# Key phase and extras of a hybrid conv/MLA decoder layer: squares by TensorE, loads in another order, key rope weights on ScalarE and VectorE

### What is the reference?

```python
def rms_norm(t, g):
    t32 = t.astype(jnp.float32)
    out = t32 * lax.rsqrt(jnp.mean(t32 * t32, axis=-1, keepdims=True) + EPS) * g.astype(jnp.float32)
    return out.astype(t.dtype)
...
        mod = c @ w_ada[l] + b_ada[l]
        shift, scale, gate = jnp.split(mod, 3, axis=-1)
        h = rms_norm(x, g_pre[l]) * (1.0 + scale[:, None, :]) + shift[:, None, :]
        proj = h @ w_in[l]
        (a_v, a_b, a_c, a_z, q_lat, kv_lat, k_rope, b_z,
         gate_a, gate_b) = jnp.split(proj, SPLIT_POINTS, axis=-1)
        y_a = short_conv_branch(a_v, a_b, a_c, a_z, conv_w[l], w_conv_out[l])
        y_b = mla_branch(q_lat, kv_lat, k_rope, b_z, cos, sin,
                         g_q[l], w_uq[l], g_kv[l], w_ukv[l], w_mla_out[l])
        m = jax.nn.sigmoid(gate_a) * y_a + jax.nn.sigmoid(gate_b) * y_b
        o = m @ w_out[l]
        x = x + gate[:, None, :] * rms_norm(o, g_post[l])
```

### What does the change do?

Three things are changed, each small in code.

1. Key phase. The `own` tiles and their squares on ScalarE, and the sum of the halo's squares on VectorE, are gone. ScalarE squares the channel-major own tokens (`h_f`) for each of eight groups of channels, and `oss` sums them over the partitions in 24 matmuls with a one-column operand of ones. `oss` stands behind `kv` 7 (before: 9) and `orb` behind `kv` 9 (before: 11). The last loads of `wada` and x come in another order, with one block of x more in the fixed list, and SyncE's wait before the small position loads is for `oss`. The order of ScalarE's and VectorE's work in the phase follows.
2. The 64 rope columns of the key weights are split by ScalarE and VectorE behind the latent columns, instead of by three operations of GpSimd for each group.
3. Later stages. ScalarE does the extras of unit n-1 after it has prepared the tiles of unit n; `mean`, `root`, `newton` and `gain` hang one unit later or so; `SPILL_Z` stands three tiles later and `SPILL_B` is written in two parts, behind `uq` 3 and `uk` 1.

```diff
--- before.py
+++ after.py
@@ -89,8 +89,8 @@
 
 KEY_LOADS = [("ada", 0), ("kw", 0), ("xt", 0), ("ada", 1), ("xt", 1), ("ada", 2), ("xt", 2), ("ada", 3), ("xt", 3), ("kw", 1),
              ("ada", 4), ("xt", 4), ("ada", 5), ("xt", 5), ("ada", 6), ("ada", 7), ("xt", 6), ("xt", 7), ("xt", 8), ("xo", 0),
-             ("own", 0), ("own", 1), ("ada", 8), ("ada", 9), ("xt", 9), ("ada", 10), ("ada", 11), ("xt", 10), ("ada", 12),
-             ("ada", 13), ("xt", 11), ("ada", 14), ("ada", 15), ("xt", 12)]
+             ("ada", 8), ("ada", 9), ("xt", 9), ("ada", 10), ("ada", 11), ("xt", 10), ("ada", 12), ("xt", 11), ("ada", 13),
+             ("xt", 12), ("ada", 14), ("xt", 13), ("ada", 15)]
 
 KEY_PRODUCTS = []
 for _m in range(EARLY):
@@ -119,11 +119,9 @@
 def _plan():
     for b in range(SB):
         _unit("kv", b, ("xt", b))
-        if b == 8:
-            TILES.extend([("own", 0), ("own", 1)])
+        if b == 7:
+            _unit("oss", 0)
         if b == 9:
-            _unit("oss", 0)
-        if b == 11:
             _unit("orb", 0)
     w1 = 0
     for j in range(KQ):
@@ -157,22 +155,22 @@
                     for b in range(SB * (j - 1) // 7, SB * j // 7):
                         _extra("level", b)
             if kind == "zz":
-                if j == 0:
+                if j == 1:
                     _extra("mean", 0)
-                if j == 1:
                     _extra("root", 0)
-                if j == 2:
+                if j == 3:
                     _extra("newton", 0)
-                if j >= 2:
-                    for b in range(SB // 4 * 3 * (j - 2) // 6, SB // 4 * 3 * (j - 1) // 6):
+                if j >= 3:
+                    for b in (2 * (j - 3), 2 * (j - 3) + 1):
                         _extra("gain", b)
                 if j % 2:
                     _unit("qr", (j // 2 % 2, j // 4), ("qr", j // 4))
                 if j in (4, 6):
                     _unit("qrt", (j // 2 - 2, 0))
             if kind == "gb":
-                if j < 4:
-                    _extra("gain", SB - 4 + j)
+                if j < 5:
+                    for b in ((10, 11), (12,), (13,), (14,), (15,))[j]:
+                        _extra("gain", b)
                 if j in (0, 1):
                     _unit("qrt", (j, 1))
                 if j in (1, 3, 5):
@@ -200,8 +198,8 @@
 
 _plan()
 FIRST = len([u for u in UNITS if u[0] in ("kv", "oss", "orb")])
-SPILL_Z = ("w1", KQ + 7 * KD + 2)
-SPILL_B = ("uk", 0)
+SPILL_Z = ("w1", KQ + 7 * KD + 5)
+SPILL_B = {("uq", 3): range(0, 6), ("uk", 1): range(6, KD)}
 W_FINAL = len(W_TILES)
 for _j in range(KD):
     TILES.append(("gate", _j))
...
@@ -713,14 +705,12 @@
                         sp.wait_ge(gate_done, before[1] + 1)
                     elif before[0] == "stat":
                         sp.wait_ge(stat_done, before[1] + 1)
-                    elif before[0] == "own":
-                        sp.wait_ge(own_sq, before[1] + 1)
                     else:
                         sp.wait_ge(wlo, W_AT[before] + 1)
                 n = {"gate": 2 * KD + i}.get(kind, i)
                 sp.dma_start(raw_tile(s)[:, 0:tile_width(t)], source[kind][n]).then_inc(raw_in[RAW_PLACE[s]], 16)
 
-            source = {"gate": wada, "stat": xall, "own": xtok, "w1": w1, "xt": xt, "uq": uq, "qr": qr,
+            source = {"gate": wada, "stat": xall, "w1": w1, "xt": xt, "uq": uq, "qr": qr,
                       "uk": uk, "uv": uv, "mo": mo, "wo": wo}
 
             sp.dma_start(c_row[0:1, :], crow).then_inc(crow_in, 16)
@@ -734,8 +724,7 @@
                     sp.dma_start(h_f[:], xo).then_inc(xo_in, 16)
                 else:
                     load(TILE_AT[t])
-            sp.wait_ge(own_sq, TB)
-            sp.wait_ge(halo_sum, 1)
+            sp.wait_ge(p_full, unit("oss", 0) + 1)
             sp.dma_start(half_mask[:], hmask.to_broadcast([P, HALO])).then_inc(pos_in, 16)
             sp.dma_start(pos_i[:], pos).then_inc(pos_in, 16)
             sp.dma_start(inv_f[:], invf.to_broadcast([P, HALF])).then_inc(pos_in, 16)
@@ -751,10 +740,11 @@
                         wait_free(sp, unit("zz", j))
                     sp.dma_start(m_a_d.ap(), m_a[:]).then_inc(ma_out, 16)
                     sp.dma_start(zgate_d.ap(), zgate[:]).then_inc(zg_out, 16)
-                if t == SPILL_B:
-                    for j in range(KD):
+                if t in SPILL_B:
+                    for j in SPILL_B[t]:
                         wait_free(sp, unit("gb", j))
-                    sp.dma_start(gate_b_d.ap(), gate_b[:]).then_inc(gb_out, 16)
+                    part = slice(SPILL_B[t].start, SPILL_B[t].stop)
+                    sp.dma_start(gate_b_d.ap()[:, part, :], gate_b[:, part, :]).then_inc(gb_out, 16)
                 if t == ("gate", 0):
 
                     for n in range(N_UNITS - 8, N_UNITS):
...
@@ -842,17 +832,6 @@
                         ins = pool.tensor_tensor(ang[:], ang[:], part[:], ALU.add)
                 ins.then_inc(tab_step, 1)
 
-            def key_rope(k):
-
-                if k % HALF_K == 0:
-                    pool.wait_ge(kw_in[k // HALF_K], 16 * (KL + 1))
-                pool.wait_ge(col_step, k + 2)
-                pool.tensor_scalar(kw_rope[:, k, :], key_rope_weights(k), a_col[:, k:k + 1], None, ALU.mult).then_inc(kwr_step, 1)
-                pool.wait_ge(kwr_step, 3 * k + 1)
-                pool.tensor_copy(kw_hi[:, k, KV_LORA:KVW], kw_rope[:, k, :]).then_inc(kwr_step, 1)
-                pool.wait_ge(kwr_step, 3 * k + 2)
-                subtract(pool, kw_lo[:, k, KV_LORA:KVW], kw_rope[:, k, :], kw_hi[:, k, KV_LORA:KVW]).then_inc(kwr_step, 1)
-
             def rope_level(g):
 
                 blocks = slice(4 * g, 4 * g + 4)
@@ -894,8 +873,6 @@
                                              ALU.add)
                 ins.then_inc(key_turned, 1)
 
-            for k in range(KD):
-                key_rope(k)
             for step in range(TAB_STEPS):
                 if step >= 1:
                     pool.wait_ge(p_full, FIRST + step)
@@ -920,11 +897,6 @@
                     if i >= 1:
                         act.wait_ge(stat_done, i)
                     act.activation(junk_a[:], x, ACT.Square, accum_out=x_ss[:, i:i + 1]).then_inc(stat_done, 1)
-                elif kind == "own":
-                    x = tile_in(act, t)
-                    if i >= 1:
-                        act.wait_ge(own_sq, i)
-                    act.activation(junk_o[:], x, ACT.Square, accum_out=o_ss[:, i, 0:1]).then_inc(own_sq, 1)
                 elif t in W_AT:
                     j = W_AT[t]
                     x = tile_in(act, t)
@@ -937,6 +909,8 @@
                     act.wait_ge(kw_in[k // HALF_K], 16 * (KL + 1))
                 act.wait_ge(col_step, k + 2)
                 act.activation(by_latent(kw_hi[:, k, 0:KV_LORA]), key_weights(kw_raw, k), ACT.Identity,
+                               scale=a_col[:, k:k + 1])
+                act.activation(kw_hi[:, k, KV_LORA:KVW], key_rope_weights(k), ACT.Identity,
                                scale=a_col[:, k:k + 1]).then_inc(kw_up, 1)
 
             def take_latents(b):
@@ -959,24 +933,25 @@
             for k in range(EARLY, KD):
                 key_high(k)
             prepare(("xt", EARLY))
+            def own_squares(k):
+                act.wait_ge(xo_in, 16)
+                act.activation(squares[:, k, :], h_f[:, k, :], ACT.Square).then_inc(own_sq, 1)
+
             for b in range(SB):
                 take_latents(b)
-                if b + SLOTS < SB:
-                    prepare(("xt", b + SLOTS))
+                if b < 2 or 5 <= b < 12:
+                    prepare(("xt", {0: 7, 1: 8}.get(b, b + 4)))
                 if b in (2, 3):
-                    prepare(("own", b - 2))
-                if b == 3:
-                    act.wait_ge(xo_in, 16)
-                    act.wait_ge(own_sq, TB)
-                    act.activation(squares[:], h_f[:, :, EXT - P:EXT], ACT.Square).then_inc(halo_sq, 1)
-                if b == 6:
-                    act.wait_ge(ro_step, 2)
+                    for k in range(4 * (b - 2), 4 * (b - 1)):
+                        own_squares(k)
+                if b == 7:
+                    act.wait_ge(ro_step, 1)
                     act.activation(r_o[:, 1, :], r_o[:, 0, :], ACT.Sqrt).then_inc(ro_root, 1)
-                if b in (11, 13, 14):
-                    prepare(W_TILES[SB + {11: 0, 13: 1, 14: 2}[b]])
-                if b >= SB - 4:
-                    for k in (2 * (b - SB + 4), 2 * (b - SB + 4) + 1):
+                if b >= SB - 5 and b < SB - 1:
+                    for k in (2 * (b - SB + 5), 2 * (b - SB + 5) + 1):
                         h_high(k)
+                if b >= SB - 3:
+                    prepare(W_TILES[SB + b - SB + 3])
 
             def y_high(i):
                 act.wait_ge(y_ready, i + 1)
@@ -1009,6 +984,8 @@
                 while place <= stop_at(n):
                     prepare(TILES[place])
                     place += 1
```

(68 more changed lines are left out.)

### What does the profiler show before the change?

How to read it: one execution, slowest core, us unless ns; L and a number is a source line. 1 busy time by engine, 2 the same in 40 slices (tenths; PEclk the granted TensorE clock), 3 DMA queues, 4 the chain that set the end, 5 groups by cost and what they waited for, 6 DMA issues and landing times.

```text
span 585.0 us, 9224 instructions; the slowest of 8 cores (577.2 to 585.0 us)
## 1 busy us (share of the span) xinstructions
PE 513.2 (88%) x3496; PEld 485.6 (83%) x3496; DVE 364.9 (62%) x694; ACT 276.4 (47%) x544; POOL 74.7 (13%) x101
## 2 busy tenths in 40 slices
PE   2797739999999999997787599789999999979995
PEld 0697729999999999996787599678888889869974
DVE  3761628567976667576666586665467653478674
ACT  3343143545665558554543265643433334484452
POOL 2660000233233000058000300000000000000000
PEclk9999767888888888999979989899999999988998
DMA  8997543776587665273431844220023202144651
GB/s 231 327 317 233 136 163 106 225 277 209 167 283 242 220 224 172 88 235 102 139 109 68 257 151 153 87 111 0 2 73 109 72 2 101 59 163 146 217 145 72
DMA packets 25373, 90.59 MB, mean 155 GB/s; under 512 B 3313, under 2 KB 3697, under 8 KB 24434
## 3 DMA queue, kind: packets, MB, share of 16 engines
q1 hardware_dynamic: 25330, 90.01, 48.0%
HBM read 85.80 MB, written 4.19 MB: 154 GB/s over the span
## 4 chain that ended last, share of the span: by engine, by line
PE 60%; DVE 13%; DMA 11%; ACT 7%; issue 7%; SPq 2%; POOL 1%; DVEq 0%; ACTq 0%
PE psum L1624 18%; PE psum L1625 17%; PE psum L1626 17%; DMA ada_raw<-in_wada 4%; DMA raw<-in_xt 3%; DMA raw<-in_w 3%; PE psum L1758 2%; DVE w_lo L788 2%; ACT w_hi L932 2%; ACT f_hi L932 2%; PE psum L1742 1%; PE psum L1744 1%; DVE f_lo L788 1%; DVE lat L1318 1%; DMA raw<-in_uk 1%
## 5 line engine op out<-in xcount | busy, mean ns | idle before, releaser
L1624 PE MATMUL psum<-h_lo,w_hi 128*128 128x256 f32 (+1 forms) x472 | 145.0, 307 | 14.2 <-DVE w_lo L788 14.2
L1625 PE MATMUL psum<-h_hi,w_lo 128*128 128x256 f32 (+1 forms) x472 | 143.6, 304 | 0.0
L1626 PE MATMUL psum<-h_hi,w_hi 128*128 128x256 f32 (+1 forms) x472 | 143.5, 304 | 0.0
L1624 PEld LDWEIGHTS psum<-h_lo,w_hi 128*128 128x128 f32 x472 | 100.6, 213 | 15.5 <-issue 15.4
L788 DVE TENSOR_TENSOR w_lo<-raw,w_hi 128x1024 fp32r<-128x1024 f32 (+1 forms) x59 | 71.0, 1204 | 53.3 <-ACT w_hi L932 53.1
L1625 PEld LDWEIGHTS psum<-h_hi,w_lo 128*128 128x128 f32 x472 | 100.5, 213 | 0.1
L1626 PEld LDWEIGHTS psum<-h_hi,w_hi 128*128 128x128 f32 x472 | 100.1, 212 | 0.0
L932 ACT ACTIVATE w_hi<-raw 128x1024 fp32r<-128x1024 f32 (+1 forms) x59 | 61.1, 1036 | 61.2 <-DMA raw<-in_xt 19.7
L1478 DVE TENSOR_REDUCE row_max<-psum 128x1 f32<-128x512 f32 (+3 forms) x40 | 24.4, 611 | 43.5 <-PE psum L1744 28.7
L1102 ACT ACTIVATE pt_hi<-psum 128x512 fp32r<-128x512 f32 (+3 forms) x38 | 21.0, 554 | 52.3 <-PE psum L1758 52.3
L1624 PE MATMUL psum<-kn_lo,pt_hi 128*128 128x256 f32 x136 | 41.3, 304 | 1.8 <-DVE pt_lo L788 1.0
(11 more groups left out here) (268 smaller groups left out, 1261.6 us busy)
## 6 DMA issues: line engine op xcount, KB each, us to landing
raw<-in_w SPq DMA_DIRECT2D x45, 512.0 KB, 4.9
raw_b<-in_w SPq DMA_DIRECT2D x22, 512.0 KB, 5.0
ada_raw<-in_wada SPq DMA_DIRECT2D x16, 512.0 KB, 8.5
raw<-in_xt SPq DMA_DIRECT2D x16, 512.0 KB, 10.4
raw<-in_xall SPq DMA_DIRECT2D x10, 512.0 KB, 4.6
raw<-in_wada SPq DMA_DIRECT2D x8, 512.0 KB, 5.2
raw<-in_mo SPq DMA_DIRECT2D x8, 512.0 KB, 3.6
raw<-in_wo SPq DMA_DIRECT2D x8, 512.0 KB, 4.2
```

Source lines behind the costliest of these rows:

```text
L1624: pe.matmul(out_, a[0], b[1], start=start, stop=False)
L1625: pe.matmul(out_, a[1], b[0], start=False, stop=False)
L1626: return pe.matmul(out_, a[0], b[0], start=False, stop=stop)
```

### How fast was the old version?

| | before |
|---|---|
| time, median of 2 (lowest to highest) | 586.07 us (585.88 to 586.26) |
| profiled execution: its own time, its span | 586.62 us, 585.0 us |
| PE, DVE, ACT, POOL busy | 88%, 62%, 47%, 13% |
| chain that ended last | PE 60%, DVE 13%, DMA 11%, ACT 7%, issue 7% |
| HBM read, written | 85.80 MB, 4.19 MB |
| spans of the 8 cores | 577.2 to 585.0 us |
| mean granted clock of the cores | 0.910 to 0.926 |

### What was predicted before the run?

The prediction saw DMA loads bounding the key phase until 54 us, then TensorE starving on waits. Key phase 8 us, rope columns 0 to 1 and later stages 12 sum to 20; less 5 for clock, 586 - 15 = 571 us, range 563 to 581.

### Did it help?

Change in run time: -8.2%.

| | before | after |
|---|---|---|
| time | 586.07 us, median (583.97 to 589.97) | 538.24 to 539.95 us |
| ratio, 95% interval | | 0.9181 (0.9137 to 0.9225) |
| profiled execution: its own time, its span | 586.62 us, 585.0 us | 553.68 us, 551.9 us |
| chain that ended last, slowest core | PE 60%, DMA 11% | PE 73%, DMA 4% |
| clock of the cores, profiled execution | 0.910 to 0.926 | six at 0.974 to 0.983, two at 0.923 and 0.925 |

The kernel is 48 us faster. The ratio leaves out the executions of the changed kernel (9 of 14, at 551.72 to 555.5 us) in which one or more pairs of cores had a lower granted clock and took about 15 us longer, so that the plain median of the 12 timed ones is 552.88 us; every execution of the kernel before whose clocks were recorded has such a pair, and part of the ratio is just that.

A forecast was written before the change was run, and what follows sets the result against it.

The forecast's parts named there:

- The clock, the step that failed: TensorE's granted clock over the kernel: a TensorE that idles less may be granted less; 5 us given back.
- The stops of the key phase: Key phase, 54 to 92 us: of 16.5 us of TensorE's waits in two places, 14 us taken as removed.
- 2 us for half clock: Key phase: 2 us gained from time at half clock, beside the 14 us of waits removed.
- net 8 us: Key phase: net gain of 8 us, from waits and half clock removed, less 8 us for the squares' products.
- The price of the squares: Key phase, `oss`: 24 float32 products, 48 passes at 0.16 to 0.2 us, add 8 us to TensorE, on the path.
- The rope columns: Key phase: GpSimd's rope columns gate TensorE only briefly in a stretch that DMA fills; 0 to 1 us gained.
- The later stages: 240 to 400 us: of TensorE's 19.1 us of waits for weight low parts, 12 us taken as gained.
- The strongest way to a slower kernel: Key phase: `oss` waits for late squares, blocks key products, and reduced clock spreads later; 590 us, slower by over 2% 0.04.

### Why was the prediction wrong in size, and its clock in sign?

The forecast was 571 us, a gain of 15 us; it came to 48 us, below the range that ended at 563 us. The main cause of the measured outcome is that TensorE waits less: between two cores that both had the lower clock, 0.81 from 92 to 200 us, the span fell from 585.0 to 551.9 us, by 33.1 us, of which 13.3 us lie in the key phase and 18.2 us in the stages from `ya` to the first scores. The other 15 us of the 48 are the clock. Each of 18 executions of the kernel before had a pair of cores at a mean clock of 0.93 or lower (36 of 72 pairs); of the changed kernel 9 of 20 executions had none (19 of 80 pairs were lower), and the 48 us are taken from such executions. A core of the changed kernel without the lower clock ended at 534.7 us, 17.2 us earlier, 13.5 us of it in the stretch behind the key phase. Apart, the key phase's part took the kernel from 584.87 us to 560 to 562 us, without a pair at the lower clock, and the late part to 569 to 570 us, with such pairs in each execution.

**The clock, the step that failed.** The prediction held that a TensorE that idles less would be granted less, and gave back 5 us for it. It took 0.81 from 92 to 200 us as the price of full work, since the clock was 1.00 at 250 to 290 us where TensorE idled. The runs show the opposite sign: with 96 products added in the two stops of the kernel before, and nothing taken away, the clock from 92 to 200 us was 1.00 instead of 0.81, 828 matmuls were done instead of 752, and in four of five executions the whole took 574 to 580 us instead of 584.87 us. In the change a core that kept the lower clock lost nothing by it (the same stretch 0.6 us shorter), and one that had the higher clock gained 14.1 us there. The error was to explain a low clock by what TensorE did during it, without looking at what it did before: the kernel before had 0.57 at 58 to 62 us, in its first stop, 0.58 in the 4 us behind it, and 0.81 at 70 to 78 us, where TensorE was busy 5.16 of 8 us, just as in full work later. The step is the largest part of the difference: the two traces are 50.3 us apart for 15 forecast, and of the 35 us between, 19 us are the clock (5 given back, 14 not forecast), 9 the key phase and 8 the later stages. Against the core with the lower clock the difference is 18 us: 5 given back, 5 in the key phase, 6 in the later stages and 2 elsewhere.

It is not a strict rule: with the stops in place and only the late stages changed, four cores had 0.99 to 1.00 in that stretch and four 0.81, and the two kinds were 11.2 us apart there in one execution; and in the changed kernel's profile two cores had 0.81 there, though their TensorE had been busy without a break from 54 us on. Fewer stops made the lower clock rarer; how they act on it is open. The added products helped in no other way: cores at the higher clock ended at a median of 568.7 us in the kernel before and at 571.3 us with the products.

The Trainium skill, "TensorE: Matmul & The Clock Gate", in the part on the clock gate, names 13/16 (81.2%) as a peak-current limit that takes a whole die when three of its cores do dense work, and advises to budget with it for an all-core kernel. By that rule all cores would be as the two at 0.92 in the changed kernel's profile, which ended at 551.9 us instead of 534.7 us. The figure agrees with the 0.81 here, and all eight cores had it in the profiled execution of the kernel before. The rule does not hold throughout: two pairs of one die differed in one execution, and with the stops filled all eight cores had a mean clock of 0.971 to 0.980.

**The stops of the key phase: mechanism right, size short.** The prediction took 14 of 16.5 us of waits as removed, and 2 us for half clock, because block 13 would load without waiting for the sums and `orb` would stand two units earlier. That was the second stop; the first, 6.0 us, hung on VectorE's order and not on SyncE's loads, as block 9's low part stood behind the halo's sum, and it went with that sum. All of the idle time went: TensorE was busy 20.43 of 38 us from 54 to 92 us before, and 38.00 after, so 17.6 us. The clock's share in the phase was more than 2 us too. Rows of the kernel before that were not priced:

```profile
62.00:66.00 4.00, 4.00 (x18) 4.00 (x18) 3.24 (x8) 0.00 (x0) 0.00 (x0) 0.58 0.49 141
86.00:90.00 4.00, 2.99 (x13) 2.88 (x13) 3.93 (x9) 1.85 (x7) 0.00 (x0) 0.50 0.27 36
90.00:94.00 4.00, 4.00 (x20) 4.00 (x19) 3.96 (x9) 1.06 (x1) 0.00 (x0) 0.60 0.25 99
94.00:106.00 12.00, 12.00 (x75) 12.00 (x74) 9.58 (x16) 6.09 (x15) 0.00 (x0) 0.81 0.29 91
```

At 0.58, 0.50, 0.60 and 0.81 the busy time in these windows (4.00, 2.99, 4.00 and 12.00 us) cost 1.7, 1.5, 1.6 and 2.3 us over that at 1.00, an estimate of 7 us from these rows. With the 17.6 us and the 7.6 us that the squares cost this gives 17 us, an estimate that meets the 17.0 us between the two traces, for the "net 8 us" of the prediction; on the core with the lower clock it was 13.3 us.

**The price of the squares: right.** 24 products of one column, as 48 passes, were put at 8 us on the path. With 21 of the 24 left out the key phase ended 7.6 us earlier and the kernel took 8.7 us less (529.8 against 538.5 us). But a part of it is a fall of the clock to 0.50 from 54 to 62 us, which was not foreseen.

**The rope columns: a little more than forecast.** They were put at 0 to 1 us; with GpSimd still doing them, and the later stages as before, TensorE waited 3.0 us for its low parts and the key phase ended about 2 us later by the median of the cores, which differ by 3 to 5 us in one run.

**The later stages: right places, size short.** Of 19.1 us of waits for low parts of weights 12 were taken as gained; the stages gave 19.6 us, and 18.2 us on the core with the lower clock. In `ya` the tie was the one named: with ScalarE's extras put back in their own unit the eight `ya` units took 29.8 us again for 21.8 us, and the kernel 8 to 9 us more. Missed was what stood beside the weights' waits. Behind the write of `zgate`, where TensorE stopped, its clock fell as well (the transfers, then two windows of the kernel before):

```profile
322.67 0.33 SPq L752 DMA_DIRECT2D m_a_d<-m_a  x1
323.05 0.42 SPq L753 DMA_DIRECT2D zgate_d<-zgate  x1
323.51 2.69 SPq L721 DMA_DIRECT2D raw<-in_w  x2
```

```profile
329.00:336.00 7.00, 1.03 (x9) 0.84 (x8) 1.36 (x2) 2.45 (x8) 3.41 (x9) 0.93 0.98 276
336.00:340.00 4.00, 3.99 (x19) 4.00 (x20) 3.94 (x9) 3.91 (x7) 0.00 (x0) 0.50 0.73 254
```

SyncE wrote at 322.67 us, and the tile that it loaded behind the write landed 10.0 us after 323.51. TensorE was busy 1.03 of 7 us, and the 4 us after that had a clock of 0.50, in which half of the work was done. Three tiles later the same write stops nothing: it is issued at 288.3 us, and TensorE is busy in all of the 11 us from 289 to 300 us, at a clock of 1.00. And behind the write of `gate_b`, which waited for the last `gb` unit, stood the second half of `uk`:

```profile
ACT w_hi L932 <- DMA raw<-in_uk: 4.2, 1, 4.2
```

```profile
PE psum L1624 <- DVE qd_lo L788: 3.0, 1, 3.0
```

ScalarE waited 4.2 us for that tile and TensorE 3.0 us for `qd_lo`, a wait for another tile than weights, that a look at weights' waits alone does not find. With the write in two parts both are gone from the lists, also in the run with ScalarE's order undone, which keeps these stages at 30.6 and 12.2 us. The two writes were not tried one without the other, nor without the shifted places of the small pieces of normalization, so that the 7.4 and 4.5 us of these stages are put down to the writes by the traces and not by a run.

**The strongest way to a slower kernel** was that `oss` would wait for squares whose input came late. It did not: all eight squares were done by 45 us, 4.9 us before `oss` began at 49.6 us.

### What carries over to other kernels?

A stop of TensorE has two prices, the idle time and the clock of what follows, and the second can be the longer: read the granted clock from the stop on to where it is 1.00 again before you decide what a stretch of full work costs, and compare two kernels on cores of like clock before you say what a change gave (here 33 us of the 48). When loads stand in one engine's list behind a wait for something that they don't need (sums, a result's write to HBM), put them ahead of it, or the wait later. And where an engine prepares the next tile and also does small pieces for the present one, the preparation goes first.

### What did the hardware show?

- The granted clock of TensorE goes by pairs of cores (0 and 1, 2 and 3, and so on): in one execution with only the late stages changed 0.968/0.971, 0.920/0.928, 0.916/0.919 and 0.968/0.973, one pair of each kind on each die.
- In all 18 executions of the kernel before that were timed beside the experiments, at least one pair was at 0.93 or lower; with the stops filled it was none in four of five. What decides for a pair is open. 0.81 stood at 70 to 78 us already, behind the first stop and before the second had happened.
- In one execution each of four kernels (the changed one, each of its parts alone, and the stops filled) two pairs had means of 0.807 to 0.859 over the whole span, and the kernel took 589.34 to 614.23 us. Why is open.
- Under the 48 passes of the 24 one-column float32 products, of 0.16 to 0.35 us each, the clock fell to 0.50, although TensorE counts as 100% busy; with 21 of the products left out it was 1.00 there.
